# Group norm's weight and bias and the factor of k moved to ScalarE, the last tile in halves, and a new order of the work

## The edit

The group norm's weight and bias and the sum with the bonus were, on VectorE, four products with addition and four additions with product with the gate, 128x128 each. Now ScalarE applies weight and bias in place (four activations of 128x128), and VectorE adds the bonus and multiplies by the gate in one 128x512 operation each. The factor 1 + (a - 1) k_a, a pass of GpSimd before, is an activation of ScalarE into the buffer KK2 that held the square of k; GpSimd only multiplies k by it. The last tile's final norm is squared, scaled and stored in two halves of 512 columns. The lists of all five engines are new; two lines of ScalarE's are shown for each side.

```diff
@@ -403,7 +403,7 @@
-        ACT_KK = steps("act_kk", ["kk2"]); ACT_RN = steps("act_rn", ["ln", "rn"]); PE_KK = steps("pe_kk", ["kk"]); POOL_KF = steps("pool_kf", ["kka", "kf"])
+        ACT_KK = steps("act_kk", ["kk2"]); ACT_RN = steps("act_rn", ["ln", "rn", "fa"]); PE_KK = steps("pe_kk", ["kk"]); POOL_KF = steps("pool_kf", ["kf"])
@@ -419,7 +419,7 @@
         ACT_SQ = steps("act_sq", ["sq"]); PE_BN = steps("pe_bn", ["bn"]); DVE_CB = steps("dve_cb", ["cb"])
         PE_VAR = steps("pe_var", ["v"]); ACT_VAR = steps("act_var", ["ln", "rs"]); DVE_VAR = steps("dve_var", ["t1"])
-        PE_GATE = steps("pe_gate", ["g"]); DVE_FIN = steps("dve_fin", [f"{k}{hp}" for hp in range(4) for k in "sg"])
+        PE_GATE = steps("pe_gate", ["g"]); ACT_FIN = steps("act_fin", [f"a{hp}" for hp in range(4)]); DVE_FIN = steps("dve_fin", ["s", "g3"])
@@ -427,7 +427,7 @@
-        ACT_Y = steps("act_y", ["sq", "ln", "ex"]); DVE_Y = steps("dve_y", ["y"])
+        ACT_Y = steps("act_y", ["sq", "ln", "ex"]); DVE_Y = steps("dve_y", ["y"]); ACT_YL = steps("act_yl", ["h0", "e0"]); DVE_YL = steps("dve_yl", ["y0"])
@@ -457,58 +457,60 @@
         RUN = {
...
             "ACT": """
-                norm*2 ts*2 lora ts sig ts sig ts*2 kk ts cum kk sig ts*3 cum s_norm ts*2 sig ts*2 kk cum kk s_tok*2 cum u s_tok norm*2 u s_tok band tr ts*2 lora neu u s_tok neu ts neu x s_z u sig ts
-                neu sig ts neu s_lora sig kk ts cum ts norm sa tr ts*2 sig kk s_sig cum s_kk neu x ts*2 neu mixp kk sa neu ts cum ts neu gsq ts norm kk band x neu gvar cum u neu ts neu u neu mixp tr
...
+                norm*2 ts*3 lora ts kk sig ts*2 cum ts*2 sig kk ts sig*2 cum ts s_norm ts*2 kk cum ts*2 kk s_tok cum s_tok*3 norm u norm u s_tok tr band u ts s_z ts neu ts lora u s_lora x neu ts sig
+                neu sig kk ts neu cum ts neu ts sig ts sig s_sig tr neu mixp kk cum ts sa ts norm ts kk x ts neu sa s_kk ts cum ts neu norm gsq band kk neu cum gvar ts*2 neu u neu gfin neu mixp x ts
...
@@ -736,12 +738,18 @@
                         sp.dma_start(out=stgm[k % 2][:, :], in_=w_dn_d[r0:r0 + 128, :]).then_inc(d_wm[k % 2].sem, 16)
                 elif kind == "y":
                     t = TSEQ[i]
+                    if i == NTILE:
+                        sp.wait_ge(*DVE_YL.at(0, "y0"))
+                        sp.dma_start(out=y_d[t * 128:(t + 1) * 128, 0:512], in_=X1[t][:, 0:512]).then_inc(d_y.sem, 16)
+                        sp.wait_ge(*DVE_Y.at(i, "y"))
+                        sp.dma_start(out=y_d[t * 128:(t + 1) * 128, 512:], in_=X1[t][:, 512:]).then_inc(d_y.sem, 16)
+                        continue
                     sp.wait_ge(*DVE_Y.at(i, "y"))
                     if t < NTILE:
                         sp.dma_start(out=y_d[t * 128:(t + 1) * 128, :], in_=X1[t][:, :]).then_inc(d_y.sem, 16)
                     else:
                         sp.dma_start(out=ys_d[:, :], in_=X1s[0:NS, :]).then_inc(d_y.sem, 16)
-            sp.wait_ge(*d_y.at(NTILE + 1)); sp.wait_ge(*d_shs.at(1)); sp.wait_ge(*d_pls.at(2)); sp.wait_ge(*d_s1.at(8))
+            sp.wait_ge(*d_y.at(NTILE + 2)); sp.wait_ge(*d_shs.at(1)); sp.wait_ge(*d_pls.at(2)); sp.wait_ge(*d_s1.at(8))
@@ -1260,14 +1268,12 @@
                     dve.tensor_tensor(out=T1[:], in0=h4(PS[B.bank(("y", i))][:, :]), in1=h4(Sq[:]), op=ALU.mult)._wait_ge(*ACT_VAR.at(i, "rs")).then_inc(DVE_VAR.sem, 1)
                 elif kind == "gfin":
                     pb = h4(PS[B.bank(p)][:, :])
-                    dve.wait_ge(*DVE_VAR.at(i, "t1"))
+                    dve.wait_ge(*DVE_CB.at(i, "cb"))
+                    dve.tensor_tensor(out=T1[:], in0=T1[:], in1=Cb[i % 2][:], op=ALU.add)._wait_ge(*ACT_FIN.at(i, "a3")).then_inc(DVE_FIN.sem, 1)
                     if i >= 2:
                         dve.wait_ge(*PE_OUT.at(i - 2, "o1"))
-                    for hp in range(4):
-                        dve.scalar_tensor_tensor(out=T1[:, hp, :], in0=T1[:, hp, :], scalar=LNG8(hp), in1=Cb[i % 2][:, hp, :], op0=ALU.mult, op1=ALU.add)._wait_ge(*DVE_CB.at(i, "cb")).then_inc(DVE_FIN.sem, 1)
-                        if hp == 0:
-                            dve.wait_ge(*PE_GATE.at(i, "g"))
-                        dve.scalar_tensor_tensor(out=mixT[i % 2][:, hp, :], in0=T1[:, hp, :], scalar=LNBc(hp), in1=pb[:, hp, :], op0=ALU.add, op1=ALU.mult)._wait_ge(*DVE_FIN.at(i, f"s{hp}")).then_inc(DVE_FIN.sem, 1)
+                    dve.wait_ge(*PE_GATE.at(i, "g"))
+                    dve.tensor_tensor(out=mixT[i % 2][:], in0=T1[:], in1=pb, op=ALU.mult)._wait_ge(*DVE_FIN.at(i, "s")).then_inc(DVE_FIN.sem, 1)
                 elif kind == "out":
                     for dh in range(2):
                         ds = slice(dh * 512, (dh + 1) * 512)
@@ -1329,6 +1335,10 @@
                     npart = 128 if t < NTILE else NS
                     if i == 0:
                         dve.wait_ge(*d_gf.at(1))
+                    if i == NTILE:
+                        dve.scalar_tensor_tensor(out=xa[:, 0:512], in0=xa[:, 0:512], scalar=yrs[:, t:t + 1], in1=GF[:, 0:512], op0=ALU.mult, op1=ALU.mult)._wait_ge(*ACT_Y.at(i, "ex")).then_inc(DVE_YL.sem, 1)
+                        dve.scalar_tensor_tensor(out=xa[:, 512:], in0=xa[:, 512:], scalar=yrs[:, t:t + 1], in1=GF[:, 512:], op0=ALU.mult, op1=ALU.mult).then_inc(DVE_Y.sem, 1)
+                        continue
                     dve.scalar_tensor_tensor(out=xa, in0=xa, scalar=yrs[0:npart, t:t + 1], in1=GF[0:npart, :], op0=ALU.mult, op1=ALU.mult)._wait_ge(*ACT_Y.at(i, "ex")).then_inc(DVE_Y.sem, 1)
                 elif kind == "wo":
                     if i == 3:
@@ -1471,13 +1481,13 @@
                     hp = i % 4
                     pb = PS[B.bank(p)]
                     if i >= 4:
-                        act.wait_ge(*DVE_CUM.at(i - 4, "cum")); act.wait_ge(*DVE_PRE.at(i - 4, "bb")); act.wait_ge(*POOL_KF.at(i - 4, "kka"))
+                        act.wait_ge(*DVE_CUM.at(i - 4, "cum")); act.wait_ge(*DVE_PRE.at(i - 4, "bb")); act.wait_ge(*ACT_RN.at(i - 4, "fa"))
                     act.activation(out=SG4[:, hp, :], in_=pb[:, 0:ST], func=AF.Sigmoid, bias=W0(hp))._wait_ge(*PE_SIG.at(i, "p")).then_inc(ACT_SIG.sem, 1)
                     act.activation(out=AS4[:, hp, :], in_=pb[:, ST:2 * ST], func=AF.Sigmoid, bias=A0(hp)).then_inc(ACT_SIG.sem, 1)
                 elif kind == "kk":
                     hp, n = i % 4, 14 * (i // 4) + 2 + 3 * (i % 4) + 1
                     if i:
-                        act.wait_ge(*PE_KK.at(i - 1, "kk"))
+                        act.wait_ge(*POOL_KF.at(i - 1, "kf"))
                     act.activation(out=KK2[:], in_=Kb[i % 2][:], func=AF.Square, scale=KKc(hp))._wait_ge(*DVE_TS.at(n, "st")).then_inc(ACT_KK.sem, 1)
                 elif kind == "cum":
                     if i >= 2:
@@ -1488,6 +1498,7 @@
                         act.wait_ge(*DVE_PRE.at(i - 1, "kkn"))
                     act.activation(out=RN[:], in_=PS[B.bank(("kk", i))][:, 0:ST], func=AF.Ln, bias=epsc[:, 0:1])._wait_ge(*PE_KK.at(i, "kk")).then_inc(ACT_RN.sem, 1)
                     act.activation(out=RN[:], in_=RN[:], func=AF.Exp, scale=-0.5)._wait_ge(*ACT_RN.at(i, "ln")).then_inc(ACT_RN.sem, 1)
+                    act.activation(out=KK2[:], in_=AS4[:, i % 4, :], func=AF.Identity, scale=KAc(i % 4), bias=OMKA(i % 4))._wait_ge(*ACT_SIG.at(i, "as")).then_inc(ACT_RN.sem, 1)
                 elif kind == "tr":
                     if i >= 2:
                         act.wait_ge(*PE_REC.at(2 * (i - 2) + 1, "y"))
@@ -1510,6 +1521,9 @@
                 elif kind == "gvar":
                     act.activation(out=Sq[:], in_=PS[B.bank(p)][:, :], func=AF.Ln, bias=epsc[:, 1:2])._wait_ge(*PE_VAR.at(i, "v")).then_inc(ACT_VAR.sem, 1)
                     act.activation(out=Sq[:], in_=Sq[:], func=AF.Exp, scale=-0.5)._wait_ge(*ACT_VAR.at(i, "ln")).then_inc(ACT_VAR.sem, 1)
+                elif kind == "gfin":
+                    for hp in range(4):
+                        act.activation(out=T1[:, hp, :], in_=T1[:, hp, :], func=AF.Identity, scale=LNG8(hp), bias=LNBc(hp))._wait_ge(*DVE_VAR.at(i, "t1")).then_inc(ACT_FIN.sem, 1)
                 elif kind == "out":
                     if i:
                         act.wait_ge(*ACT_OUT.at(i - 1, "sq"))
@@ -1538,6 +1552,14 @@
                     t = TSEQ[i]
                     npart = 128 if t < NTILE else NS
                     added = DVE_DN.at(((NFB - 1) * NTILE + t) * 2 + 1, "x") if t < NTILE else DVE_XS.at(0, "x1")
+                    if i == NTILE:
+                        act.activation(out=xb16[i % 2][:, 0:512], in_=X1[t][:, 0:512], func=AF.Square, scale=1.0 / 32, accum_out=rsd[:, 0:1])._wait_ge(*DVE_DN.at(((NFB - 1) * NTILE + t) * 2, "x")).then_inc(ACT_YL.sem, 1)
+                        act.activation(out=yrs[:, t:t + 1], in_=rsd[:, 0:1], func=AF.Identity, bias=epsc[:, 2:3])._wait_ge(*ACT_YL.at(0, "h0")).then_inc(ACT_YL.sem, 1)
```

(43 more changed lines are left out.)

52 lines of the change are left out of this document (15 added, 37 removed).

## What the kernel has to compute

```python
a = jax.nn.sigmoid(a0 + za @ a_lora_up)
g = jax.nn.sigmoid(zg) @ g_lora_up
kk = heads(k * k_k)
kk = kk * lax.rsqrt(jnp.sum(kk * kk, axis=-1, keepdims=True) + NORM_EPS)
k = k * (1.0 + (a - 1.0) * k_a)                      # the factor of k
...
S_final, y = lax.scan(step, S0, xs)                  # the recurrence
mu = jnp.mean(y, axis=-1, keepdims=True)
var = jnp.mean(jnp.square(y - mu), axis=-1, keepdims=True)
y = ((y - mu) * lax.rsqrt(var + GN_EPS)).reshape(B, T, RWKV_W) * ln_x_g + ln_x_b
bonus = jnp.sum(r * k * r_k, axis=-1, keepdims=True) * v
y = (y + bonus.reshape(B, T, RWKV_W)) * g
...
y_prompt = _rmsnorm(x_prompt_after_mlp, norm_f_g)
```

## Where the time went without the edit

| what | before |
|---|---|
| time, median of 3 (lowest to highest) | 997.5 us (996.58 to 1000.48) |
| the profiled execution's own time | 998.36 us |
| its span on the slowest core (cores 988.5 to 996.8) | 996.8 us |
| granted TensorE clock, mean of that core | 0.979 |
| busy: TensorE / VectorE / ScalarE / GpSimd | 908.6 / 634.5 / 542.9 / 179.4 us |
| chain that ended last: PE / DVE / issue / ACT / DMA | 64 / 12 / 8 / 8 / 7 % |

### Its profile

The page is one execution under the profiler, slowest core; times in us unless marked ns, Lnnn a source line. Parts: engine busy times, 40 slices in busy tenths (PEclk is TensorE's granted clock), DMA queues, the critical chain, the costliest instruction groups (busy, mean ns, idle before and its releaser), DMA issues.

```text
span 996.8 us, 28729 instructions; the slowest of 8 cores (988.5 to 996.8 us)
## 1 busy us (share of the span) xinstructions
PE 908.6 (91%) x11747; PEld 534.6 (54%) x11824; DVE 634.5 (64%) x1306; ACT 542.9 (54%) x1102; POOL 179.4 (18%) x247
## 2 busy tenths in 40 slices
PE   1689898989999899998799999999999999999997
PEld 1446666566766666666564545444444445545443
DVE  2975999789989999889764454334324343333457
ACT  2668979678898878886566222311231111242345
POOL 0221535335253534233010000000000000000000
PEclk9869999999999999999999999999999999999999
DMA  9844132221133212024644852223133111110115
GB/s 256 251 158 115 50 108 66 66 90 41 42 111 108 66 45 87 6 76 135 222 153 155 254 193 67 85 64 106 56 95 104 48 38 46 62 43 1 64 66 210
DMA packets 38315, 99.94 MB, mean 100 GB/s; under 512 B 5372, under 2 KB 15514, under 8 KB 38170
## 3 DMA queue, kind: packets, MB, share of 16 engines
q1 hardware_dynamic: 38186, 98.11, 31.1%
HBM read 78.71 MB, written 19.85 MB: 99 GB/s over the span
## 4 chain that ended last, share of the span: by engine, by line
PE 64%; DVE 12%; issue 8%; ACT 8%; DMA 7%; SPq 1%; POOL 0%; DVEq 0%; ACTq 0%; POOLq 0%
PE ps L1095 21%; PE ps L1075 20%; PE ps L876 6%; PE ps L1056 3%; DMA stgm<-w_down 2%; PE ps L833 2%; DVE QB L1244 1%; DMA stgp<-g_lora_up 1%; PE ps L787 1%; PE ps L969 1%; PE ps L950 1%; PE ps L957 1%; DVE UB L1239 1%; DMA X<-x 1%; ACT L1485 1%
## 5 line engine op out<-in xcount | busy, mean ns | idle before, releaser
L1095 PE MATMUL ps<-WDN,actT 128*128 128x512 bf16 x998 | 225.2, 379 | 3.4 <-ACT WDN L1430 1.9
L1075 PE MATMUL ps<-H2T,WUP 128*128 128x512 bf16 x1001 | 226.5, 379 | 1.6 <-issue 0.5
L1532 ACT ACTIVATE rl<-ps 128x512 bf16<-128x512 f32 x128 | 74.8, 595 | 279.3 <-PE ps L1075 188.5
L1095 PEld LDWEIGHTS ps<-WDN,actT 128*128 128x128 bf16 x1024 | 99.7, 98 | 121.6 <-issue 2.4
L1075 PEld LDWEIGHTS ps<-H2T,WUP 128*128 128x128 bf16 x1024 | 99.3, 98 | 117.8 <-issue 0.3
L1299 DVE TENSOR_TENSOR actT<-rl 128x512 bf16<-128x512 bf16 x128 | 53.1, 426 | 169.7 <-PE ps L1095 107.9
L1313 DVE SCALAR_TENSOR_TENSOR X<-ps,rs,X 128x512 f32<-128x512 f32 x128 | 92.5, 747 | 84.7 <-PE ps L1095 84.7
L876 PE MATMUL ps<-hT,WIN 128*128 128x257 bf16 x896 | 122.4, 288 | 21.0 <-DVE hT L1152 9.3
L876 PEld LDWEIGHTS ps<-hT,WIN 128*128 128x128 bf16 x896 | 86.9, 102 | 44.1 <-issue 10.1
L1462 ACT ACTIVATE TMP<-ps,pder 128x256 f32<-128x256 f32 x112 | 52.8, 476 | 41.9 <-PE ps L876 41.2
L1244 DVE TENSOR_TENSOR QB<-ps,QB 128x512 bf16<-128x512 f32 x80 | 54.6, 683 | 13.5 <-PE ps L969 13.1
(11 more groups left out here) (261 smaller groups left out, 1626.0 us busy)
## 6 DMA issues: line engine op xcount, KB each, us to landing
stgm<-w_up SPq DMA_DIRECT2D x32, 512.0 KB, 4.0
stgm<-w_down SPq DMA_DIRECT2D x32, 512.0 KB, 4.1
stgw<-w_in SPq DMA_DIRECT2D x9, 1024.0 KB, 11.7
xin<-x SPq DMA_DIRECT2D x16, 512.0 KB, 5.7
xo<-x SPq DMA_DIRECT2D x16, 512.0 KB, 4.0
x<-xo SPq DMA_DIRECT2D x16, 512.0 KB, 5.0
X<-x SPq DMA_DIRECT2D x16, 512.0 KB, 5.7
y<-X SPq DMA_DIRECT2D x16, 512.0 KB, 2.7
```

The source lines that it names most:

```text
L1075: o = pe.matmul(pb[:, :], lhsT=WUP[fb % 2][:, c, fc * 128:(fc + 1) * 128], rhs=H2T[g][:, c, :], start=(c == 0), stop=(c == 7))
L1095: o = pe.matmul(pb[:, :], lhsT=actT[:, fc, k * 128:(k + 1) * 128], rhs=WDN[fb % 2][:, fc, dh * 512:(dh + 1) * 512], start=(fc == 0), stop= ...
L1532: act.activation(out=rl[o % 2][:, :], in_=PS[B.bank(p)][:, :], func=AF.Relu)._wait_ge(*PE_UP.at(o, "p")).then_inc(ACT_UP.sem, 1)
```

## Expected

Between 100 and 500 us no engine alone was taken as the limit, afterwards TensorE alone (484 of 498 us). 997.5 - 5 (VectorE's relief) - 0.7 (the end) = 991.8 us, range 985 to 999.

## Timing with the edit

The kernel needs nearly the same time, 0.36% more.

| | before | after |
|---|---|---|
| time, median of 8 runs (lowest to highest) | 998.07 us (996.51 to 1001.27) | 1001.97 us (1001.1 to 1059.93) |
| ratio to before, 95% interval | | 1.0036 [1.002, 1.0052] |
| profiled execution, its span (cores) | 998.36, 996.8 us (988.5 to 996.8) | 1001.69, 1000.1 us (992.8 to 1000.1) |
| granted TensorE clock of the slowest core | 0.979 | 0.982 |
| busy TensorE / VectorE / ScalarE / GpSimd | 908.6 / 634.5 / 542.9 / 179.4 us | 912.2 / 611.8 / 572.0 / 155.5 us |

The change made the kernel slower by 0.36%, some 3.6 us.

The account below looks back on a forecast made before the run.

Parts of the forecast that it names:

- the change leaves that part as it is but for its last tile: After about 500 us TensorE alone sets the pace, 484 of 498 us; only the last tile there changes.
- the sign: Whole kernel: faster by over 0.5% at 0.53, within 0.5% at 0.36, slower by over 0.5% at 0.11.
- The 5 us from VectorE's relief: Between 100 and 500 us VectorE loses some 23 us of work, of which about 5 us reaches the end.
- the fifth: Share of VectorE's 23 us relief between 100 and 500 us expected to reach the end, about 5 us.
- ScalarE's added load: Between 100 and 500 us ScalarE gets 28 us more, standing at 350 of 400 us, an engine with room.
- The last tile in halves: At the end, half the last square done ahead and the first half's store leaving sooner, together about 0.7 us.
- The strongest way to the slower side: ScalarE's Neumann-step PSUM drains held up by added activations; 28 us showing by a quarter, 1003.8 us; slower over 0.5%: 0.11.

## Looking back

### Why the prediction was wrong

The forecast was 991.8 us, range 985 to 999; the kernel took 1001.97 us, outside the range, and by the ratio 3.6 us more than before instead of 5.7 less.

**The main cause of the measured outcome** is not in the moved work but in the new order, in SyncE's list where the recurrence hands over to the MLP. With nothing but that part of SyncE's list put back, the changed kernel went from 1000.36 to 995.23 us on one chip (ratios to before 1.0055 [1.0033, 1.0076] and 1.0007 [0.9985, 1.0028]), and on another the repaired kernel stood at 1.0001 [0.9983, 1.0019]. The store of the last tile of x1 was issued 16.2 us after its projection, and 8.2 us with the old order; VectorE waited 7.18 us for its landing before it copied a transposed tile, and TensorE 2.75 us for that copy (4.2 us on the slowest core of a second execution). The delay has two parts, the final state's four stores ahead of the 14th tile's store, and weight loads ahead of the last one; with either alone put right the kernel took 1.0019 [0.9997, 1.004] and 1.0009 [0.9992, 1.0027] of before. The forecast said of the time after 500 us that the change leaves that part as it is but for its last tile. That is the step that failed for the sign: the diff had new lists for all five engines, SyncE's too, and I priced none of them. The range's upper end, 999 us, had no term for it.

**The 5 us from VectorE's relief did not come either.** The step was: VectorE loses 27 us, 23 of them between 100 and 500 us, and a fifth reaches the end. VectorE lost 22.7 us in all and 15 in the stretch (361 to 346), in part because its whole-tile addition takes 752 ns and not 682. With the hand-over put right the kernel stands at 1.0007 [0.9985, 1.0028] of before: the fifth was a guess, and nothing of it can be measured. Four readings show why busy time was the wrong measure. The fuller of the two engines was busy for 320.8 us between 100 and 450 us before (VectorE, mean of the cores) and for 320.4 after (ScalarE). TensorE's idle time in these 350 us was 27.2 us before and 27.0 with the repair. Its waits for VectorE by name, between 100 and 500 us (mean of the cores), came to 21.9 us before and to 21.6 with the repair, though VectorE was busy for 15 us less. And with the factor of k back on GpSimd, 17 us less of ScalarE, the kernel was 11 us slower (1012.8 us), not faster, as that brings k later. I read this so: what TensorE waits for there is the hand-over of single results between engines that each work down a fixed list. The largest such wait by its sum, from 100 to 500 us on the slowest cores, is the same in both kernels: before, TensorE waited 6.6 us in 14 waits for VectorE's masked product LW (L1233), after, 6.5 us in 13 (L1241). How far another order of the lists could turn the relief into time was not tried and stays open.

**Whether VectorE's relief gave anything before 500 us cannot be told.** Up to 500 us TensorE was idle for 73.9 us before and 69.9 in the repaired kernel, but on one chip an old kernel that differs from the one before only in one store behind 500 us stood at 70.7, and the repaired kernel there at 70.7 too. Between 500 and 550 us the new lists are the worse ones: 2.7 and 2.2 us idle with the old lists and operations, 4.3 to 5.5 in the changed kernel and all its repairs. The waits by name that grew there are those for VectorE (0.1 us at most with the old ones, 1.1 to 1.6 in the changed and the repaired kernel, mean of the cores) and for ScalarE (2.0 to 2.4, then 2.9 to 4.0). The timeline of the changed kernel shows one piece of that. TensorE's part of the recurrence (L1002) is done before 512 us, but ScalarE, in its order, first waits for a weight load to convert it, and its product SAb behind it is late for TensorE:

```profile
511.60 0.31 PE L1002 MATMUL ps<-Xb,QB 64*64 64x65 bf16 x8
...
513.10 1.06 ACT L1440 ACTIVATE WDN<-stgm 128x1024 bf16<-128x1024 f32 x1 [1.91 <-DMA stgm<-w_down]
514.07 0.58 ACT L1546 ACTIVATE rl<-ps 128x512 bf16<-128x512 f32 x1
...
514.54 0.38 ACT L1516 ACTIVATE SAb<-ps 128x260 bf16<-128x260 f32 x1
...
514.98 0.22 PE L1014 MATMUL ps<-SAb,BK 64*64 64x65 bf16 x2 [1.23 <-ACT SAb L1516]
...
515.29 1.64 ACT L1526 ACTIVATE T<-T,pcol,pder 128x128 f32<-128x128 f32 x4
```

ScalarE's idle time ahead of these conversions is 36.3 us in the whole of the changed kernel's trace and 16.6 in that of before. In two traces of the repaired kernel it is 32.1 and 32.9 us, so this cost stays where SyncE's order is put right. That it makes up the difference from 500 to 550 us is argued from the traces, no run isolates it.

**ScalarE's added load** was foreseen at 28 us between 100 and 500 us; the stretch went from 321 to 352 us on the slowest cores, 31. The sum came out nearly right from two prices that were too low. The four 128x128 activations were put at 1.2 us; they take 1.64 us from start to end (the last row above), at 493 ns each, as they overlap. The factor of k was put at 0.42 us, the time of a 128x256 activation without tile operands for scale and bias; it takes 585 ns. At their measured lengths the moved pieces come to 39 us. Against that stand the table loads of ScalarE (1.28 us each): between 100 and 500 us the new list has 14 where the old one had 18, 5 us less. What the rest is was not looked for. The Trainium skill, "ScalarE: Activation LUTs", section "What ACT_TABLE_LOAD costs", gives 186 ns plus 0.833 ns for each element, 93 ns for each scale or bias read from a [128,1] operand, and an overlap of about 93 ns for activations back to back. By that page the estimate is 479 ns for 128 elements and 585 ns for 256 with both operands, and 4 x 386 + 93 = 1.64 us for the four; the trace agrees, with 493 ns, 585 ns and 1.64 us. Its figure for a table load, 1283 ns, is the trace's too.

**The last tile in halves** was put at 0.7 us and gave some 0.5 (7.5 to 7.0 us from the last matmul's start to the end, one execution of each).

**The strongest way to the slower side**, ScalarE's drains of PSUM held up by the added pieces, was not what happened: it had a price of 1003.8 us, near the measured time, but for the wrong reason. TensorE's waits for ScalarE between 100 and 500 us grew from 4.2 to 4.8 us only (mean of the cores), and putting back a part of SyncE's list, which moves no load, took the kernel back to 1.0007 of before. Putting the factor of k back on GpSimd took 1.6 us off TensorE's waits for ScalarE, and made those for VectorE 5.5 us longer.

### What to carry to other kernels

Where each engine works down a fixed list, read the diff of the lists as well as that of the operations, the list of the engine that issues the transfers first: look for a store that frees a buffer or that another engine waits for, and count what now stands ahead of it (here 16.2 us from product to store in place of 8.2, and 4.8 us of the kernel's time). Busy time taken off the fullest feeder is not worth a share of the relief. Read what TensorE waits for that engine in that stretch, by name, and ask which of these waits the relief shortens: here 15 us less work of VectorE left waits of 21.9 us at 21.6. And an operation moved without its list fitted to it can cost far more than its own length: 21 us for 64 activations of half a microsecond each.

### What the runs showed that I had not expected

- Old operations in the new lists took 1021.62 us and one moved operation in the old lists 1020.54 us, while new operations in new lists took 1001.97 and old in old 998.07: lists that do not fit their operations cost 2% here; how much of it a better place for the moved pieces would save was not tried. The waits behind one late piece in these traces show the engines keeping to their order (SAb behind a conversion, 1.23 us of TensorE). The Trainium skill, "TensorE: Matmul & The Clock Gate", section "Architectural detail: the array is 16× 32×32, not 1× 128×128", says that the queues of ScalarE and VectorE are strictly first in, first out. The trace agrees for ScalarE: SAb's data was there before 512 us, and it started at 514.54 us, behind the conversion at 513.10 us.
- The granted TensorE clock was a little lower in the kernels with more waits: on one chip, in the mean of all cores over the executions that the ratios count, 0.984 in the kernel before and in the repaired one, 0.979 in the new lists with the old operations, and 0.974 in the old lists with the group norm moved. Part of what the waits cost may thus be slower matmuls and not idle time; no run separates the two.
- What a late store costs depends on the list around it: the same late store cost nothing in the kernel before (0.9987 [0.9966, 1.0008]).
